# An encoder layer on eight cores: two blocks of x loaded first, ones columns beside v, and the relative bias as a factor on the softmax weights

**Profiler page.** How to read it: one execution, slowest core, us unless ns; L and a number is a source line. 1 busy time by engine, 2 the same in 40 slices (tenths; PEclk the granted TensorE clock), 3 DMA queues, 4 the chain that set the end, 5 groups by cost and what they waited for, 6 DMA issues and landing times.

```text
span 909.4 us, 12223 instructions; the slowest of 8 cores (903.8 to 909.4 us)
## 1 busy us (share of the span) xinstructions
PE 803.2 (88%) x4339; PEld 349.9 (38%) x4419; DVE 493.1 (54%) x518; ACT 424.3 (47%) x511; POOL 290.1 (32%) x205
## 2 busy tenths in 40 slices
PE   0265699999889999998999999999999999999993
PEld 0121234445323333333444444444444444444441
DVE  0225669766412237477877777777777732114333
ACT  0244584877456566555754454444454421112111
POOL 3325510133211435352343544544544441000001
PEclk9997789999999999999999999999999999999997
DMA  9993491996493110517843343344334169302622
GB/s 166 158 288 77 64 147 19 184 146 95 69 191 73 48 47 3 185 47 170 210 47 35 36 46 35 35 43 40 35 37 46 13 61 184 39 1 93 185 92 93
DMA packets 112187, 81.46 MB, mean 90 GB/s; under 512 B 71680, under 2 KB 91520, under 8 KB 112000
## 3 DMA queue, kind: packets, MB, share of 16 engines
q0 software_dynamic: 88608, 37.52, 36.3%
q1 hardware_dynamic: 23520, 43.15, 15.1%
HBM read 101.40 MB, written 16.78 MB: 130 GB/s over the span
## 4 chain that ended last, share of the span: by engine, by line
PE 73%; DVE 10%; issue 6%; ACT 4%; DMA 3%; POOL 2%; SPq 1%; DVEq 0%; ACTq 0%; POOLq 0%
PE psum L669 32%; PE psum L689 15%; PE psum L516 7%; PE psum L605 5%; PE psum L588 3%; DVE xn L952 3%; PE psum L567 3%; PE psum L570 2%; DMA prm<-tfar 2%; DVE t_acc L976 2%; PE psum L519 2%; PE psum L591 2%; DMA wring<-ada_w 2%; DVE yt L1062 1%; SPq L294 1%
## 5 line engine op out<-in xcount | busy, mean ns | idle before, releaser
L669 PE MATMUL psum<-h,uring 128*128 128x512 bf16 x1380 | 303.4, 379 | 4.2 <-ACT h L863 1.8
L669 PEld LDWEIGHTS psum<-h,uring 128*128 128x128 bf16 x1408 | 137.4, 98 | 169.7 <-issue 4.8
L689 PE MATMUL psum<-gbuf,wd 128*128 128x512 bf16 x691 | 155.8, 379 | 2.0 <-POOL gbuf L439 0.8
L516 PE MATMUL psum<-hy,wring 128*128 128x512 bf16 x498 | 126.3, 401 | 25.3 <-ACT hy L741 20.5
L439 POOL TENSOR_TENSOR gbuf<-cg,cv 128x1024 bf16<-128x1024 f32 x44 | 104.0, 2364 | 20.9 <-DVE cv L1093 20.5
L689 PEld LDWEIGHTS psum<-gbuf,wd 128*128 128x128 bf16 x704 | 68.8, 98 | 84.6 <-issue 2.1
L847 ACT ACTIVATE pbuf<-psum 128x1024 bf16<-128x1024 f32 (+1 forms) x112 | 78.1, 704 | 46.5 <-PE psum L570 37.1
L896 ACT ACTIVATE cg<-psum,prm 128x1024 f32<-128x1024 f32 x44 | 53.0, 1204 | 92.3 <-PE psum L669 88.0
L429 POOL DMA_DIRECT2D uring<-w_up x44 | 39.7, 904 | 156.0 <-PE psum L669 143.7
L516 PEld LDWEIGHTS psum<-hy,wring 128*128 128x128 bf16 x512 | 50.7, 100 | 96.7 <-issue 46.2
L1106 DVE SCALAR_TENSOR_TENSOR x2b<-psum,prm,x2b 128x512 f32<-128x512 f32 x32 | 23.8, 750 | 116.8 <-PE psum L689 112.5
(11 more groups left out here) (109 smaller groups left out, 924.0 us busy)
## 6 DMA issues: line engine op xcount, KB each, us to landing
wring<-ada_w POOLq DMA_DIRECT2D x12, 1024.0 KB, 13.8
uring<-w_up POOLq DMA_DIRECT2D x44, 256.0 KB, 4.4
xn<-xT SPq DMA_DIRECT2D x8, 1024.0 KB, 15.5
xb<-xT SPq DMA_DIRECT2D x8, 1024.0 KB, 14.2
x2d<-xb SPq DMA_DIRECT2D x8, 1024.0 KB, 5.1
x2b<-x2d SPq DMA_DIRECT2D x8, 1024.0 KB, 11.1
outT<-x2b SPq DMA_DIRECT2D x32, 256.0 KB, 2.9
wd<-w_down POOLq DMA_DIRECT2D x8, 704.0 KB, 19.5
```

The costliest lines, as they stand in the source:

```text
L516: mm = h.matmul(bank(i % 3), w[:, kc, mc * 128:(mc + 1) * 128], hy[:, kc, cols(t)], start=kc == 0, stop=kc == 7)
L669: mm = h.matmul(bank(b), uring[n % NU][:, kc, :], h2[:, kc, cols(t)], start=kc == 0, stop=kc == 7)
L689: mm = h.matmul(bank(d % 4), wd[m][:, kc, :], gbuf[kc][:, cols(t)], start=kc == 0, stop=kc == NFC - 1)
```

**Timings so far.**

| | before |
|---|---|
| time, median of 3 (us) | 911.58 (911.42 to 911.70) |
| the profiled execution: time / span of its slowest core (us) | 910.97 / 909.4 |
| busy in the span: TensorE / VectorE (DVE) / ScalarE (ACT) / GpSimd (POOL) | 88% / 54% / 47% / 32% |
| chain that ended last: TensorE / DVE / issue / ACT / DMA | 73% / 10% / 6% / 4% / 3% |
| TensorE busy in 50 to 125 us / 125 to 250 us / 250 to 425 us | 50.9 of 75 / 119.2 of 125 / 161.7 of 175 |

**Task.**

```python
mod = jax.nn.silu(c) @ ada_w[l] + ada_b[l]
sh1, sc1, g1, sh2, sc2, g2 = jnp.split(mod, 6, axis=-1)
h = modulate(rmsnorm(x, norm1_g[l]), sh1, sc1)
proj = h @ w_in[l]
xr, gr, q, k, v = jnp.split(proj, splits, axis=-1)
y_rnn = rg_lru_group(xr, gr, rnn_conv_w[l], rnn_conv_b[l], rg_wa[l], rg_ba[l],
                     rg_wx[l], rg_bx[l], rg_lambda[l])
y_att = chunk_attention_group(q, k, v, rel_bias[l])
y = jnp.concatenate([y_rnn, y_att], axis=-1) @ w_out[l]
x = x + g1[:, None, :] * y
h = modulate(rmsnorm(x, norm2_g[l]), sh2, sc2)
up = causal_dwconv(h @ w_up[l], ffn_conv_w[l], ffn_conv_b[l])
ug, uv = jnp.split(up, 2, axis=-1)
x = x + g2[:, None, :] * ((jax.nn.silu(ug) * uv) @ w_down[l])
return rmsnorm(x, final_g)

# in chunk_attention_group, for chunks of 64 frames that see themselves and 8 chunks back:
bias = rel_bias[:, jnp.clip(rel, -REL_CLIP, REL_CLIP) + REL_CLIP]
s = jnp.einsum('bnqhd,bnkhd->bnhqk', q, kb).astype(jnp.float32) * scale
s = s + bias.astype(jnp.float32)[None, None]
s = jnp.where(valid[None, :, None, None, :], s, NEG_INF)
p = jax.nn.softmax(s, axis=-1).astype(v.dtype)
o = jnp.einsum('bnhqk,bnkhd->bnqhd', p, vb)
```

**Patch.** The start is put in another order: the first two blocks of x are loaded before the small parameters, the squares and the normalization that GpSimd did go to DVE (with a share of the modulation), the ring of squares has eight places in place of four, and the loads of the input projection's weights wait for the last block of x. The taps of the convolution and the recurrent gates come at later tiles (the first gate at tile 31 in place of 11, the others 5 tiles later than before), with the adaLN pieces where they were. In the attention the v tiles have columns of ones between the two heads of a pair, so that one matmul per head gives values and denominator on all 128 output columns; the identity matmuls are gone, the table of near biases is taken to its exponential once, and DVE multiplies it onto the softmax weights and clears the far corner. The results of a head pair now lie in halves of two PSUM banks, and are copied, and their logarithm taken, in two instructions each. Buffers move to make room, and GpSimd loads one block of the down projection's weights later.

```diff
-CONV_AT = {8: 0, 12: 1, 16: 2, 19: 3, 22: 4, 25: 5, 28: 6, 31: 7}
-GATE_AT = {11: 0, 32: 1, 38: 2, 44: 3, 50: 4, 56: 5, 62: 6, 68: 7}
+CONV_AT = {13: 0, 16: 1, 19: 2, 21: 3, 24: 4, 27: 5, 29: 6, 32: 7}
+TAP_AT = {}
+for _i, _u in CONV_AT.items():
+    TAP_AT.setdefault(_i + 1, []).extend([(_u, 0), (_u, 1)])
+    TAP_AT.setdefault(_i + 2, []).append((_u, 2))
+GATE_AT = {31: 0, 37: 1, 43: 2, 49: 3, 55: 4, 61: 5, 67: 6, 73: 7}
...
+AT_M, _m = {}, 0
+for _k, _s in enumerate(STEPS):
+    _m += (_s[3] < 4) + (_s[3] >= 3)
+    AT_M[_k] = _m
...
-    vt = alloc("vt", [128, 16, 512], BF16, at=VT)
+
+    vt = [alloc("vt%d" % i, [128, 4, 192], BF16, at=VT + 1536 * i if i < 11 else XRP + 1536 * (i - 11)) for i in range(16)]
...
-    sq1 = [alloc("sq1_%d" % i, [128, 512], BF16, at=PB + 10240 + 1024 * i) for i in range(4)]
+    sq1 = [alloc("sq1_%d" % i, [128, 512], BF16, at=PB + 6144 + 1024 * i) for i in range(8)]
...
-    acc = [alloc("acc%d" % i, [128, 512], F32, at=WR + 2048 * i) for i in range(2)]
-    psq = alloc("psq", [128, 512], F32, at=WR + 4096)
-    accb = [alloc("accb%d" % i, [128, 512], BF16, at=WR + 6144 + 1024 * i) for i in range(2)]
+    xb = [[alloc("xb%d_%d" % (t, k), [128, 4, 512], F32, at=a) for k, a in enumerate(ab)]
+          for t, ab in enumerate(((HY, HY + 8192), (XRP + 8192, WR), (AR, AR + 8192), (HY, HY + 8192)))]
+    acc = alloc("acc", [128, 512], F32, at=TMP + 16384)
+    psq = alloc("psq", [128, 512], F32, at=TMP + 18432)
+    accb = alloc("accb", [128, 512], BF16, at=TMP + 20480)
...
+    def v_tile(i):
+        return vt[i].rearrange("p c (y w) -> p c y w", w=64)[:, :, 0:3:2, :]
+
+    def v_bank(i):
+        return bank(i % 3).rearrange("p (c x w) -> p c x w", x=2, w=64)
...
-        for k in range(2):
-            h.dma_start(out=xn[0][:, 4 * k:4 * k + 4, :], in_=x_v[:, 4 * k:4 * k + 4, cols(0)]).then_inc(sem["x%d" % k], 16)
-        for dst, src in ((p_adab, ada_bT), (p_n1g, n1g), (p_cw, cw), (p_cb, cb), (p_ba, rba), (p_bx, rbx), (p_lam, rlam),
+        for dst, src in ((p_adab, ada_bT), (p_n1g, n1g)):
+            h.dma_start(out=dst, in_=src[:, :]).then_inc(sem["prm0"], 16)
+
+        def load_xn(t):
+            for k in range(2):
+                h.dma_start(out=xn[t][:, 4 * k:4 * k + 4, :], in_=x_v[:, 4 * k:4 * k + 4, cols(t)]).then_inc(sem["x%d" % (2 * t + k)], 16)
+
+        load_xn(0)
+        load_xn(1)
+        for dst, src in ((p_cw, cw), (p_cb, cb), (p_ba, rba), (p_bx, rbx), (p_lam, rlam),
                          (p_n2g, n2g), (p_nfg, nfg), (p_fcw, fcw), (p_fcb, fcb), (p_far, tfar)):
             h.dma_start(out=dst, in_=src[:, :]).then_inc(sem["prm"], 16)
 
         e.wait_ge("w3", 16)
-        for t in range(1, 4):
-            for k in range(2):
-                h.dma_start(out=xn[t][:, 4 * k:4 * k + 4, :], in_=x_v[:, 4 * k:4 * k + 4, cols(t)]).then_inc(sem["x%d" % (2 * t + k)], 16)
-        e.wait_ge("n1_h", 16)
+        load_xn(2)
+        load_xn(3)
...
+        e.wait_ge("x7", 16)
+        e.wait_ge("mod_mm", 4)
+        for i in range(4):
+            weights(i, win_v, i + 1)
         h.dma_start(out=wabd[:], in_=wa_bd[:, :]).then_inc(sem["wab"], 16)
         h.dma_start(out=wxbd[:], in_=wx_bd[:, :]).then_inc(sem["wxb"], 16)
-        for t in range(4):
-            x = xn[t]
-            for kc in range(1, 8, 2):
-                s = 8 * t + kc
-                e.wait_ge("x%d" % (2 * t + kc // 4), 16)
-                if s >= 4:
-                    e.wait_ge("n1_mm", s - 3)
-                h.tensor_tensor(sq1[s % 4][:], x[:, kc, :], x[:, kc, :], ALU.mult).then_inc(sem["n1_sqp"], 1)
-            if t == 2:
-                e.wait_ge("mod_mm", 1)
-                weights(0, win_v, 1)
-            elif t == 3:
-                e.wait_ge("mod_mm", 2)
-                weights(1, win_v, 2)
-            e.wait_ge("n1_rstd", t + 1)
-            for kc in range(5, 8):
...
-                h.tensor_tensor(x[:, kc, :], x[:, kc, :], rstd1[t % 2][:], ALU.mult).then_inc(sem["n1_xp"], 1)
-        e.wait_ge("mod_mm", 4)
-        weights(2, win_v, 3)
-        weights(3, win_v, 4)
...
         late_ada(4)
+        late_ada(5)
+
+        e.wait_ge("n1_ha", 24)
+        e.wait_ge("rg_tap", 24)
+        for i in range(16):
+            h.memset(vt[i][:, :, 64:128], 1.0).then_inc(sem["vones"], 1)
         rg_product(0)
-        late_ada(5)
         late_ada(6)
         rg_product(1)
...
+        e.wait_ge("st2_mm", 3)
+        load_d(0)
         e.wait_ge("at_o", NP)
         load_d(1)
...
         stats1(0)
-        for i in range(4):
+        mod_piece(0)
+        stats1(1)
+        for i in range(1, 4):
             mod_piece(i)
         for i in range(80):
             ip_tile(i)
-            if i in (3, 6, 10):
-                stats1({3: 1, 6: 2, 10: 3}[i])
+            if i == 5:
+                stats1(2)
+            elif i == 9:
+                stats1(3)
...
-            near = min(256 - d0, n)
-            far = d0 + n == 640
             for x in range(2):
                 pr = slice(x * 64, (x + 1) * 64)
-                mm = h.matmul(bank(sb + x, n), ks[pr, c, kb * 128:(kb + 1) * 128], qs[pr, c, q0:q0 + n], start=True, stop=False)
-            for x in range(2):
-                if near > 0:
-                    mm = h.matmul(bank(sb + x, near), ident_bf[:], Etab[:, 2 * c + x, d0:d0 + near], start=False, stop=not far)
-                if far:
-                    mm = h.matmul(bank(sb + x, 64, n - 64), ident_bf[:], mask[:], start=False, stop=True)
+                mm = h.matmul(bank(sb + x, n), ks[pr, c, kb * 128:(kb + 1) * 128], qs[pr, c, q0:q0 + n], start=True, stop=True)
             mm.then_inc(sem["at_s"], 1)
 
         def values(k):
             qt, c, first, last, kb, t0, n, d0, sb = geom(k)
             g = qt * 4 + c
             e.wait_ge("at_p", k + 1)
+            e.wait_ge("at_m", AT_M[k])
             if first and g == 0:
                 e.wait_ge("rg_act", 5 * 7 + 2)
+                e.wait_ge("vones", 16)
             elif first:
-                e.wait_ge("at_yc", g)
-                e.wait_ge("at_ln", g)
+                e.wait_ge("at_yc", 2 * g)
+                e.wait_ge("at_ln", 2 * g)
+
             p = pbuf[k % 4]
-            for x in range(2):
-                pr = slice(x * 64, (x + 1) * 64)
-                hh = 2 * c + x
-                h.matmul(psum[pr, YB * 512 + t0:YB * 512 + t0 + n], vt[:, kb, hh * 64:(hh + 1) * 64], p[:, x, 0:n], start=first, stop=last)
-            for x in range(2):
-                pr = slice(x * 64, (x + 1) * 64)
-                mm = h.matmul(psum[pr, DB * 512 + t0:DB * 512 + t0 + n], ones_bf[:, 0:64], p[:, x, 0:n], start=first, stop=last)
+            for x, b in ((0, YB), (1, DB)):
+                mm = h.matmul(psum[:, b * 512 + t0:b * 512 + t0 + n], vt[kb][:, c, 64 * x:64 * x + 128], p[:, x, 0:n], start=first, stop=last)
...
         def norm1(t):
             x = xn[t]
             for kc in range(0, 8, 2):
                 s = 8 * t + kc
                 e.wait_ge("x%d" % (2 * t + kc // 4), 16)
-                if s >= 4:
-                    e.wait_ge("n1_mm", s - 3)
-                h.activation(sq1[s % 4][:], x[:, kc, :], AF.Square).then_inc(sem["n1_sqa"], 1)
+                if s >= 8:
+                    e.wait_ge("n1_mm", s - 7)
+                h.activation(sq1[s % 8][:], x[:, kc, :], AF.Square).then_inc(sem["n1_sqa"], 1)
...
+            for kc in range(4 if t < 2 else 8):
+                e.wait_ge("n1_xn", 8 * t + kc + 1)
+                h.activation(hy[:, kc, cols(t)], xn[t][:, kc, :], AF.Identity, bias=sh1[:, kc:kc + 1], scale=p_gm1[:, kc:kc + 1]).then_inc(sem["n1_ha"], 1)
...
+                e.wait_ge("vones", 16)
+                h.activation(v_tile(4 * t + mc), v_bank(i), AF.Copy).then_inc(sem["ip_act"], 1)
...
         norm1(0)
+        norm1(1)
+        e.wait_ge("prm", 16 * 10)
+        h.activation(p_cl, p_lam, AF.Exp, scale=-1.0).then_inc(sem["pre_act"], 1)
+        e.wait_ge("pre_act", 2)
+        h.activation(p_cl, p_cl, AF.Ln, bias=1.0).then_inc(sem["pre_act"], 1)
         h1(0)
-        norm1(1)
         h1(1)
         norm1(2)
         h1(2)
+        norm1(3)
+        h1(3)
         e.wait_ge("pre_dve", 6)
         e.wait_ge("pad", 4)
         conv(0)
-        norm1(3)
-        h1(3)
-        gate_tanh(0)
-        decay(0)
-        conv(1)
-        root(0)
...
+            if i == 31:
+                e.wait_ge("etab", 8)
+                h.activation(Etab[:], tn[:], AF.Exp).then_inc(sem["etab"], 1)
...
-            h.activation(lr[g % 2][:], bank(DB), AF.Ln).then_inc(sem["at_ln"], 1)
+            h.activation(lr[g % 2][0:64, :], psum[64:128, YB * 512:YB * 512 + 512], AF.Ln).then_inc(sem["at_ln"], 1)
+            h.activation(lr[g % 2][64:128, :], psum[0:64, DB * 512:DB * 512 + 512], AF.Ln).then_inc(sem["at_ln"], 1)
...
+        def squares1(t):
+            for kc in range(1, 8, 2):
+                s = 8 * t + kc
+                e.wait_ge("x%d" % (2 * t + kc // 4), 16)
```

(118 more changed lines are left out.)

59 lines of the change are left out of this document (17 added, 42 removed).

**Effect.** Change in run time: +0.81%.

| | before | after |
|---|---|---|
| time, median (us) | 911.64 | 920.38 (917.18 to 921.20) |
| ratio, 95% interval | | 1.0081 (1.0048 to 1.0115) |
| the profiled execution: time / span of its slowest core | 910.97 / 909.4 | 921.20 / 919.4 |

The change makes the kernel 0.8% slower. Some executions of every kernel are slower, with the cores of one die at a lower clock: the medians of this document take them in, the ratios and their intervals use only the others, against the kernel before measured in the same sitting (911.6 to 913.1 us). The page of after: span, busy time by engine, the slices of 23 us with TensorE's granted clock, and the chain that ended last.

The account below looks back on a forecast made before the run. TensorE waits at the start and is nearly always busy in the attention, where DVE becomes the limit in one stretch. 911.6 - 12 (start) - 5 (attention) = 894.6 us; predicted 894, 8 times in 10 between 877 and 909.

Parts of the forecast that it names:

- The start: Input projection: tile 15 ends at about 101 us, 23 us gained; after 11 us of new waits, net 12 us gained.
- new waits for adaLN weights: Between tile 15 and the attention: GpSimd issues adaLN loads after recurrent products, the last with less lead; 11 us charged.
- The removed matmuls: Attention: near-bias matmuls cost about 1.2 us per eight steps, fewer tile-shape changes maybe as much again; 10.87 becomes 9.4 us.
- Values and denominators: Attention: they cost the same as before, since the two heads' 64-column matmuls already ran side by side.
- DVE as the limit: Attention at 350 to 375 us: DVE's 7.3 us per eight steps gets about 4 more, limiting them at 11 to 12 us.
- The strongest way to the other side: Value matmuls wait 0.2 us for DVE in 112 steps, adaLN waits eat the start's gain: 925 us; slower 0.08.

**Why the prediction was wrong.**

The forecast was 894 us: 12 us gained at the start, 5 us in the attention. Measured were 920.4 us, a ratio of 1.0081. The main cause is in the attention: the multiply by the bias table and the clear of the far corner put DVE between the exponential and the value matmuls. There it is late, because it also has the second norm's items, and because its operations are held up by GpSimd's. With the waits of TensorE came a lower clock. Without multiply and clears the same kernel took 893.6 us; with them, but with GpSimd's squares and sums cut to a few columns, 901.9 us; with the second half of each of the 16 norm items moved from DVE to ScalarE, 907.1 us.

The stage from the first scores to the up projection went from 171.6 to 194.3 us: 6.8 us more in the first 16 of the 112 steps, 3.3 us less up to the results of the tenth head pair, 15.5 us more from there to the sixteenth (called the worst stretch here), where DVE has norm items too, and 3.8 us more behind.

- **The start: right.** The prediction put the end of projection tile 15 at 101 us, a gain of 23 us, and charged 11 us of new waits for adaLN weights. The trace has 102.0 us, 22.2 us gained. Waits for those loads were 11.4 us, but 2.8 us of them stood before too, so 8.6 us are new. In all 10.4 us are given back up to the first scores; the clock, 0.94 from 130 us on where it was 0.99, took part in it. The first scores come 11.8 us earlier. With the new start and the old attention the kernel took 900.8 us, 0.9871 of before.
- **The removed matmuls: right in kind, too large.** Eight steps were put at 9.4 us where DVE is no limit, against 10.87: 1.5 us less. In the changed kernel such intervals took 9.8 us three times, where they had taken 10.9, but the six of them up to the tenth head pair saved only 3.3 us together. Without the multiply, where DVE really is no limit, eight steps saved 0.7 us in the mean there and 0.9 us in the worst stretch. Values and denominators in 128 columns cost no more than the pairs of 64 columns did.
- **DVE as the limit: the step that failed.** The prediction added up DVE's work (7.3 us in eight steps, plus 4) and took the sum, 11 to 12 us, for the pace of the steps that also carry norm items. The added work was even less: DVE's busy time in the worst stretch rose from 43.4 to 61.9 us, which is 3.1 us in eight steps and not 4, and makes 10.3 us in all. But four of its six intervals took 13.7 to 15.3 us, and the stretch 81.7 us in place of 66.2. DVE itself was idle for 20 us of it. It works in order, feeds the value matmuls on one side and waits for TensorE and ScalarE on the other: when a multiply or a clear stands behind a norm item and an operation of GpSimd, TensorE waits up to 2.9 us for it (11.0 us in the stretch, none before), and afterwards DVE waits for the output projection (9.5 us) and for the exponential (7.5 us), which this delayed. A busy share is a lower bound of the pace, not the pace.
- **GpSimd's effect was left out.** The added work was priced as if each operation took its time alone. A multiply of 256 columns takes 0.28 us alone, and 463 ns in the mean over the attention; the addition of the shift takes 588 ns in the mean with GpSimd cut and 938 ns with it there. The same cut in the kernel before changed nothing (ratio 1.0002), although it took 9 us off DVE's busy time in the same stretch. So the conflict was there all along, and had no price until the change made TensorE wait for DVE.
- **Either of two remedies was enough for the worst stretch.** Cutting GpSimd brought it from 81.7 to 66.5 us, moving the norm items' second half off DVE brought it to 66.7 us with GpSimd untouched. Either takes DVE's load in that stretch from 61.9 us to 50.5 or 52.2 us. No run has both. From these loads it seems that the multiply is late far more often as the load grows; that is a reading of three points, and in each of them the clock moved too. And neither remedy is free of the price: without multiply and clears the stretch took 60.8 us.
- **The first 16 steps: not in the sum.** They took 28.5 us in place of 21.7, and 23.3 us without multiply and clears, so 5.2 us of the 6.8 are theirs. The longest single wait is of this kind: the first value matmul waits 3.2 us, while DVE finishes a recurrent scan, which the later gates push into the attention, and a small operation of the adaLN vector (2.09 us), and only then comes to its multiply. The second copy adds to it: TensorE waited 4.9 us for the copies in these steps in place of 1.2, and 17.1 us in place of 5.0 for all head pairs. With the old attention behind the new start the late scan cost nothing: on two cores of one execution, with the same work on DVE, the steps took 24.9 us at a clock of 0.73 and 21.7 us at 0.92.
- **The clock was not in the sum, and its share is large.** It was 0.85 in the worst stretch. TensorE was busy for 61.7 us there, and for 52.4 us at 1.00 with half of the norm items moved, with the same matmuls: 9.3 us of the 15.0 us between the two kernels are busy time, the rest waits. That the identity matmuls are gone doesn't bring the clock down here by itself, for it is 1.00 without the multiply too. What does is not shown: with GpSimd cut it is 0.95, although TensorE waits less for multiplies and clears (2.0 us) than with half of the norm items moved (6.6 us at 1.00). In the first 16 steps of the changed kernel it was 0.57, and matmuls added there to keep TensorE active brought it to 0.82 and the steps from 28.5 to 28.1 us, so there it costs next to nothing. The kernel with the added matmuls took 915.4 us, 5 us less than the changed one, with the difference in the worst stretch, where both have the same program: why is open.
- **Behind the sixteenth head pair: not in the sum either.** The 3.8 us are a wait for the last product of the attention (3.4 us in place of 1.6) and a clock of 0.84 in place of 1.00. Without the multiply 2.6 us of them remained; no run took them apart.
- **The strongest way to the other side** was named as value matmuls that each wait 0.2 us for DVE, with the whole gain of the start eaten by adaLN waits, which was said to give 925 us (its terms, 911.6 + 112 x 0.2 - 5, give 929); slower had a chance of 8 in 100. The mechanism was the right one; the waits were few and long in place of short and everywhere, and the start's gain stayed. That the time came out near this figure is chance.

**What to carry to other kernels.**

Before work is moved from an engine that is the bottleneck onto one with idle time, ask where in the chain it will stand, and which long operations stand in front of it in that engine's order. In this kernel DVE with work for 93% of the old pace (61.9 of 66.2 us) cost 15 us against that pace; with work for 76 to 79% it cost nothing against it, but still took the 5 us that the removed matmuls had saved. An engine's conflicts with another engine, harmless while nobody waits for it, can get a price when a chain runs through it. Waits in a matmul stage can come with a lower clock, and then the matmuls pay as well (here 9.3 of 15.0 us). And cut a change in two when its parts act in different stages: here the new start alone gains 1.3%, and the sum of both loses 0.8%.

**What the runs showed of the hardware.**

- A DVE multiply of two bf16 tiles in SBUF, issued at 347.39 us behind a GpSimd operation on float32 tiles that ran from 347.33 for 1.26 us, took 1.36 us, where the same multiply takes 0.28 us beside an idle GpSimd. Means over the attention with GpSimd's work whole and cut: 541 and 421 ns (512 columns), 463 and 302 ns (256 columns), 938 and 588 ns for the addition of a scalar to a float32 tile with a bf16 result (512 columns; the quickest of them took 0.49 us).
- A bf16 multiply of 512 columns takes DVE 0.42 us when left alone, one of float32 inputs (hy) 0.68 us.
- A copy of 64 partitions from PSUM takes as long (680 ns, 512 columns) as one of 128 (691 ns): splitting one over two banks by partitions doubles its time.
- Two matmuls with 64 output columns each, in different halves of the array, ran side by side: four of them, 512 columns long, took 0.56 us from the first to the start of what follows, and the two of 128 output columns in their place 0.52 us.
- The same 136 matmuls of the old attention kept TensorE busy for 18.0 us at a granted clock of 0.92 and for 21.6 us at 0.73, on two cores of one execution.
